# Two transformer blocks on one core: twelve of sixteen experts computed for 128 slots each

## What was changed

The stream order becomes gate, up, down for every expert, 6 chunks each, and all loops of the stage are unrolled. Four experts (`DENSE`) are computed for all 256 tokens as before, twelve (`ROUTED`) for 128 slots each. While expert 0 is multiplied, the chip counts each expert's tokens, ranks them (expert 0 first, then those with more than 128 tokens, then by index), and writes the number of each one's first chunk to `first_chunk`. SP reads it into a register for each of 15 experts and loads chunks from there. PE builds `ranked` (a token's place in each routed expert), DVE `sel` (token by slot) and `selt` (slot by token), 0/1 matrices. The tokens' inputs are turned and split (`utok_hi`, `utok_lo`), and for each pair of routed experts PE gathers 2 x 128 columns by matmuls with `sel` into `pair_x`, in four pieces. A routed expert has the slots stationary and the weights moving: 4 x 24 matmuls of 256 columns (`slot_rows`) and 2 x 12 of 512 (`slot_down`). Its hidden rows are weighted by `slot_w`, turned and split; its output is split (`slot_y`) and scattered by 16 matmuls with `selt` into banks 4 to 7, which gather the sum of all twelve; it is added to `h` once, at the end. `sq` lends its space to `slot_out`. The diff, cut to its core:

```diff
-    out += gate(0) + upx(0)
-    for e in range(1, EXPERTS):
-        out += gate(e) + dnx(e - 1) + upx(e)
-    out += dnx(EXPERTS - 1)
+    for e in range(EXPERTS):
+        out += gate(e) + upx(e) + dnx(e)
...
@@ SP
+            sp.wait_ge(*routed("dve", "experts_known"))
+            for x in range(1, EXPERTS):
+                chunk = sp.value_load(first_chunk[0:1, x - 1:x], min_val=I_MOE, max_val=expert_at(EXPERTS - 1))
+                for c in range(6):
+                    i = expert_at(x) + c
+                    sp.wait_ge(s("lo_ready"), i - RING + 1)
+                    sp.dma_start(raw[:, i % RING, :], W[bass.ds(chunk + c, 1)].rearrange("a p c -> (a p) c"))\
+                        .then_inc(s(f"raw_loaded{i % RING}"), 16)
...
@@ PE
+            def dense_down(x, j):
+                for m, half in ((0, 0), (2, 0), (0, 1), (1, 0), (1, 1), (2, 1), (3, 0), (3, 1)):
+                    pe.wait_ge(s("moe_hid"), 2 * x + half + 1)
+                    for k in (2 * half, 2 * half + 1):
+                        ins = three(...)
...
+            for x in range(DENSE):
+                for c in range(4):
+                    dense_rows(x, c)
+                    if x == 0 and c == 0:
+                        turn_combine()
+                        count_tokens()
+                    elif x == 0 and c == 1:
+                        spread_first()
+                        read_experts()
+                        turn_places()
+                    elif x == 0 and c == 2:
+                        rank_tokens()
+                if x >= 2:
+                    for j in range(2):
+                        spread_places(4 * (x - 2) + j, j)
+                dense_down(x, 0)
+                if x == 1:
+                    turn_inputs()
+                elif x == 2:
+                    for j in range(2):
+                        spread_places(2 + j, 2 + j)
+                elif x == 3:
+                    weigh_slots()
+                    for c in range(3):
+                        gather(0, c)
+                dense_down(x, 1)
+            gather(0, 3)
...
+            for r in range(ROUTED):
+                for c in range(4):
...
+                    slot_rows(r, c)
+                if r == 0:
+                    for b in range(4, 8):
+                        mm(ps[:, b, :], sel[:, 0, 0, :], zero[:].to_broadcast([P, 512]), start=True, stop=False)
+                else:
+                    for half in range(2):
+                        scatter(r - 1, half)
+                turn_slots(r)
+                if p + 1 < PAIRS:
+                    for c in (2 * (r % 2), 2 * (r % 2) + 1):
+                        gather(p + 1, c)
+                for j in range(2):
+                    slot_down(r, j)
...
@@ ACT, a routed expert
+                split(c0 + RING)
+                product(c0 + 1)
+                fn(slot_sg, ps[:, 0, :], ACT.Silu).then_inc(s("moe_silu"), 1)
+                for c in (1, 2):
+                    split(c0 + c + RING)
+                act.wait_ge(s("slot_turned"), r + 1)
+                fn(slot_hi, ps[:, 2, :].rearrange("p (f s) -> p f s", f=4), ACT.Copy).then_inc(s("moe_hi"), 1)
+                if p + 1 < PAIRS:
+                    for c in (2 * (r % 2), 2 * (r % 2) + 1):
+                        gathered_high(p + 1, c)
+                split(c0 + 3 + RING)
+                for j in range(2):
+                    product(c0 + 4 + j)
+                    fn(slot_y[0][:, 512 * j:512 * j + 512], ps[:, 2 + j, :], ACT.Copy).then_inc(s("y_hi"), 1)
+                    split(c0 + 4 + j + RING)
...
@@ DVE, a routed expert
+                for c in range(3):
+                    split(c0 + c + RING)
+                dve.wait_ge(s("chunk_used"), c0 + 4)
+                stt(slot_mid, ps[:, 1, :], slot_w[:, r:r + 1], slot_sg, ALU.mult, ALU.mult).then_inc(s("moe_gated"), 1)
+                tt(slot_lo, ps[:, 2, :].rearrange("p (f s) -> p f s", f=4), f32(slot_hi), ALU.subtract).then_inc(s("moe_hid"), 1)
+                if p + 1 < PAIRS:
+                    for c in (2 * (r % 2), 2 * (r % 2) + 1):
+                        gathered_low(p + 1, c)
+                split(c0 + 3 + RING)
+                for j in range(2):
+                    tt(slot_y[1][:, a], ps[:, 2 + j, :], f32(slot_y[0][:, a]), ALU.subtract).then_inc(s("y_lo"), 1)
+                    split(c0 + 4 + j + RING)
```

More of the change, by code:

```diff
@@ L168 @@
 NCONST_B = _at
+CONST_M = {}
+_at = 0
+for _n, _k in (("upto", 128), ("count", 128), ("own", 1), ("chunk", 1), ("order", 16)):
+    CONST_M[_n] = (_at, _k)
+    _at += _k
+NCONST_M = _at
 def shape_constants():
@@ L205, in shape_constants @@
     put(b, CONST_B, "recip", np.broadcast_to(rec.reshape(1, -1), (P, 1024)))
+    m = np.zeros((P, NCONST_M), f)
+    put(m, CONST_M, "upto", (p[:, None] <= p[None, :]).astype(f))
+    put(m, CONST_M, "count", np.arange(P, dtype=f)[None, :])
+    put(m, CONST_M, "own", p.astype(f)[:, None])
+    put(m, CONST_M, "chunk", (I_MOE + 6 * p).astype(f)[:, None])
+    put(m, CONST_M, "order", np.where(np.arange(EXPERTS) == 0, -2.0 * EXPERTS - 8, EXPERTS - np.arange(EXPERTS)).astype(f)[None, :])
     tl = np.linspace(0.0, 1.0, T, dtype=f)[:, None]
@@ L323, in program @@
         y = alloc(stack, "y", [KT, T])
[L324 removed]
+        with ExitStack() as st:
+            sq = alloc(st, "sq", [KT, T])
+        slot_out = alloc(stack, "slot_out", [2, D], F32R)
         std = alloc(stack, "std", [T])
@@ L448, in bcol, with mcol, flat, piece_bank @@
             return conb[:, c0:c0 + n]
+        def mcol(name):
+            c0, n = CONST_M[name]
+            return conm[:, c0:c0 + n]
+        def flat(x):
+            return x.rearrange("p a t -> p (a t)")
+        pair_x = ((xhi, xlo), (uhi, ulo))
+        slot_sg, slot_mid = flat(sg[:])[:, 0:DE], flat(hmid[:])[:, 0:DE]
+        ranks = flat(hmid[:])[:, 0:2 * EXPERTS + EXPERTS * EXPERTS]
+        slot_hi, slot_lo = (flat(x[:])[:, 0:DE].rearrange("p (f s) -> p f s", f=DE // P) for x in (ehi, elo))
+        slot_y = [slot_out[:, i, :] for i in range(2)]
+        def piece_bank(p, c):
+            return (0, 1, 3, 2)[c] if p == 0 else c % 2
         ug, vg = gm[:, 0], gm[:, 1].rearrange("p (t a) c -> p t (a c)", t=TT)
@@ L1076, in _ @@
[L1076 to L1091, removed]
@@ new lines, in _, with slot_rows @@
+            pe.wait_ge(*routed("dve", "slot_w_ready"))
+            gather(0, 3)
+            def slot_rows(r, c):
+                i, bank = expert_at(DENSE + r) + c, c // 2
+                weights_ready(i)
+                sl = i % RING
+                o = ps[:, bank, (c % 2) * 256:(c % 2 + 1) * 256]
+                x0, x1 = (x[:, :, (r % 2) * P:(r % 2 + 1) * P] for x in pair_x[r // 2 % 2])
+                for k in range(KT):
+                    if c == 0 and r % 2 == 0 and k % 2 == 0:
+                        pe.wait_ge(s("x_lo"), 4 * (r // 2) + k // 2 + 1)
+                    w0, w1 = (w[:, sl, k * 256:(k + 1) * 256] for w in (whi, wlo))
+                    ins = three_rows(mm, o, x0[:, k, :], x1[:, k, :], w0, w1, k == 0, k == KT - 1)
+                used(ins)
@@ new lines, in turn_slots, with scatter @@
+            def turn_slots(r):
+                pe.wait_ge(s("moe_gated"), 2 * DENSE + r + 1)
+                for f in range(4):
+                    ins = nc.tensor.transpose(ps[:, 2, f * P:(f + 1) * P], slot_mid[:, f * P:(f + 1) * P], ident)
+                ins.then_inc(s("slot_turned"), 1)
+            def scatter(r, half):
+                pe.wait_ge(s("y_lo"), 2 * r + half + 1)
+                for k in range(4 * half, 4 * half + 4):
+                    o = ps[:, 4 + k // 2, (k % 2) * T:(k % 2 + 1) * T]
+                    for q in range(2):
+                        ins = mm(o, slot_y[q][:, k * P:(k + 1) * P], selt[:, r, :], start=False,
+                                 stop=r == ROUTED - 1 and k % 2 == 1 and q == 1)
+                    if r == ROUTED - 1 and k % 2:
+                        ins.then_inc(s("scattered"), 1)
@@ L1110, in _ @@
+            for half in range(2):
+                scatter(ROUTED - 1, half)
+            for c in range(4):
+                sum_part("final", 0, c, y)
         @block.scalar
@@ L1515, in expert_high @@
[L1515 to L1516 removed]
+            def expert_high(x, j):
+                act.wait_ge(s("moe_weighted"), 2 * x + j + 1)
                 fn(ehi[:, 2 * j:2 * j + 2, :], hmid[:, 2 * j:2 * j + 2, :], ACT.Copy).then_inc(s("moe_hi"), 1)
[L1519 to L1523 removed]
```

387 lines of the change are left out of this document (284 added, 103 removed).

## The program it belongs to

```python
grp_p = softmax(t @ wr_g + br_g)                      # 4 groups, t is (256, 1024)
grp_w, grp_idx = top_k(grp_p, 1)
in_grp = the 4 expert logits of the chosen group
top_l, top_e = top_k(in_grp, 2)
top_w = softmax(top_l) * grp_w
combine = (256, 16) matrix: top_w at the two chosen experts, else 0
hid = silu(einsum('td,edf->etf', t, w_gate)) * einsum('td,edf->etf', t, w_up)   # f = 512
out = einsum('etf,efd->td', hid * combine.T[:, :, None], w_down)
```

## Baseline

| | us |
|---|---|
| median of 3 runs | 1921.66 (1920.54 to 1923.59) |
| profiled execution | 1925.99 |
| its span, first to last instruction | 1924.2 |
| mean granted TensorE clock | 0.959 of full |
| PE busy / DVE / ACT | 1802.9 / 1183.5 / 751.1 |
| weight splits: DVE L1563 x237, ACT L1121 x237 | 542.7, 452.0 |

### Profiler output for the unedited kernel

One profiled execution on the slowest core, in us unless ns is written; L12 is line 12 of the kernel. 1 busy time (PEld: TensorE's weight loads), 2 busy tenths in 40 slices (PEclk: granted clock), 3 DMA queues, 4 the chain that ended last, 5 costly groups with the idle time before them and its releaser, 6 DMA issues.

```text
span 1924.2 us, 32664 instructions
## 1 busy us (share of the span) xinstructions
PE 1802.9 (94%) x13596; PEld 1696.6 (88%) x13596; DVE 1183.5 (62%) x1567; ACT 751.1 (39%) x855; POOL 10.9 (1%) x24
## 2 busy tenths in 40 slices
PE   6899669999998999999999999998999999999998
PEld 6889447899997768999999988888899999999997
DVE  6577883676777575455654666645466555665555
ACT  1222253455333224663333554433334334344342
POOL 0000000000000000000100000000000000000000
PEclk8899788999999999999988999998899999999999
DMA  8255421266674212445644432332244545545552
GB/s 316 96 197 194 155 89 47 105 245 254 252 255 166 88 66 88 153 177 216 236 153 153 167 140 89 110 133 110 103 182 174 196 176 187 182 174 196 176 185 76
DMA packets 43581, 310.74 MB, mean 161 GB/s; under 512 B 5240, under 2 KB 5625, under 8 KB 6953
## 3 DMA queue, kind: packets, MB, share of 16 engines
q1 hardware_dynamic: 41904, 302.80, 43.5%
q0 software_dynamic: 1200, 5.58, 0.9%
q10 hardware_dynamic: 392, 1.12, 0.2%
HBM read 308.44 MB, written 1.05 MB: 161 GB/s over the span
## 4 chain that ended last, share of the span: by engine, by line
PE 79%; DVE 14%; ACT 3%; issue 3%; DMA 1%; ACTq 0%; SPq 0%; DVEq 0%
PE ps L534 22%; PE ps L536 21%; PE ps L535 21%; DVE macc L1575 3%; DVE wlo L1563 2%; ACT whi L1121 2%; PE ps L658 1%; PE ps L589 1%; PE ps L590 1%; PE ps L591 1%; PE ps L607 1%; PE ps L547 1%; PE ps L645 1%; DVE y L1618 1%; DVE small L1727 1%
## 5 line engine op out<-in xcount | busy, mean ns | idle before, releaser
L1563 DVE TENSOR_TENSOR wlo<-raw,whi 128x2048 fp32r<-128x2048 f32 x237 | 542.7, 2291 | 395.0 <-ACT whi L1121 394.0
L534 PE MATMUL ps<-uhi,whi 128*128 128x256 f32 x2496 | 720.2, 289 | 16.1 <-DVE ulo L1605 4.2
L535 PE MATMUL ps<-uhi,wlo 128*128 128x256 f32 x2496 | 712.5, 285 | 0.0
L536 PE MATMUL ps<-ulo,whi 128*128 128x256 f32 x2496 | 712.0, 285 | 0.0
L1121 ACT ACTIVATE whi<-raw 128x2048 fp32r<-128x2048 f32 x237 | 452.0, 1909 | 310.8 <-PE ps L536 291.1
L534 PEld LDWEIGHTS ps<-uhi,whi 128*128 128x128 f32 x2496 | 484.7, 194 | 26.1 <-issue 18.2
L535 PEld LDWEIGHTS ps<-uhi,wlo 128*128 128x128 f32 x2496 | 485.0, 194 | 0.9 <-issue 0.7
L536 PEld LDWEIGHTS ps<-ulo,whi 128*128 128x128 f32 x2496 | 484.6, 194 | 0.0
L534 PE MATMUL ps<-hid_hi,whi 128*128 128x256 f32 x512 | 145.2, 284 | 2.1 <-ACTq L1294 1.6
L534 PE MATMUL ps<-ehi,whi 128*128 128x256 f32 x512 | 144.5, 282 | 0.0
L536 PE MATMUL ps<-hid_lo,whi 128*128 128x256 f32 x512 | 144.1, 282 | 0.0
(11 more groups left out here) (368 smaller groups left out, 2052.6 us busy)
## 6 DMA issues: line engine op xcount, KB each, us to landing
raw<-weights_in SPq DMA_DIRECT2D x277, 1024.0 KB, 4.8
mstart<-mod_start_in SPq DMA_DIRECT2D x4, 2048.0 KB, 19.7
w1c<-cmp_w_in POOLq DMA_DIRECT2D x1, 2048.0 KB, 12.6
h<-x_in SPq DMA_DIRECT2D x1, 1024.0 KB, 7.6
ctx<-ctx_in SPq DMA_DIRECT2D x1, 1024.0 KB, 18.5
y<-decay_in ACTq DMA_DIRECT2D x1, 1024.0 KB, 4.8
out<-y SPq DMA_DIRECT2D x4, 256.0 KB, 2.5
conb<-const_b_in POOLq DMA_DIRECT2D x1, 656.0 KB, 7.2
```

The lines of the kernel that those rows point to most:

```text
L534: mm(o, w0, x0, start=first, stop=False, **kw)
L535: mm(o, w1, x0, start=False, stop=False, **kw)
L536: return mm(o, w0, x1, start=False, stop=last, **kw)
L1563: tt(wlo[:, sl, :], raw[:, sl, :], f32(whi[:, sl, :]), ALU.subtract).then_inc(s("lo_ready"), 1)
```

## Expected

PE's matmuls bound the old kernel; next, a 22.8 us load loop per routed expert. Dense end 1500.1, seam 1.9, ten experts 228.5, last two 22.5 + 23.7: last scatter 1776.7, span 1788.0; forecast 1788, range 1764 to 1825.

## Measured

The edit saved 6.2% of the run time.

The changed kernel takes **1804.72 us** (median of 4, 1797.62 to 1808.83); beside it the kernel before took 1922.62, so the ratio is 0.9375 with an interval of 0.9354 to 0.9396. The forecast was 1788, in a range of 1764 to 1825: sign and range held, and the saving is 118 us where 134 were said. The narrower band that the forecast itself gave (22 to 24 us an expert, 1778 to 1802) was missed: the time lies between it and the 1806 to 1815 of rival 2. The profiled execution took 1808.83 us, 4.1 above the median, as that of before did; its span is 1807.0 where the working came to 1788.0. The 19 us between these two are what has to be found.

What follows compares the result with a forecast made beforehand.

Steps and rivals of the forecast that it cites:

- rival 2: Routed experts: PE's idle 2 us halves the clock once an expert, +1.5 to 2.3 us each, 1806 to 1815; 15%.
- What bounds before: Expert stage of the kernel before: PE's matmuls bind, 288 of 256 columns, 34.39 us an expert.
- PE's sum: Routed expert: PE's matmuls, scatter, gather and transposes sum to 21.0 us, against 34.4 before.
- Rival 3: Routed down: a 512-column matmul costs 0.43 us, PE 25.9 an expert, 37 us more, 1825; 5%.
- The loop through the ring: Routed experts: loop through DVE, load, splits and gather takes 22.8 us, longer than PE's 21.0, so it binds.
- The wait before the transposes: Routed expert: PE waits 1.9 us before `turn_slots`, put down to DVE's `slot_mid`.
- the load as a constant: Routed loop: each load takes 4.96 us from DVE's release to ACT's start, taken from one QKV row.
- the prediction's own sign of being wrong: Routed part: wrong if the clock falls, ACT never waits for DMA, or PE waits elsewhere; clock 1.00 expected after 1500.
- the last step: End of the span: what follows the last routed `silu` was worked out as 29.0 us.
- The dense part: Four dense experts from 1342.5: 137.6 us plus 1.5, 3.3, 5.4 and 9.8, ending at 1500.1.
- Rival 4: Routed part: clock stays at 1.2 GHz, about 40 us an expert, 206 us more, 1994, slower than before; 3%.
- rival 5: Routed part: register-addressed loads land late or unrolled code starves a queue, 26 to 33 us an expert, 1830 to 1910; 5%.

Runs made afterwards that it cites:

- e6: Changed kernel with a fourth raw buffer in the routed part and `slot_mid` ahead of VectorE's split of the chunk two ahead; 1773.98 us, ratio 0.9216.
- e1: Changed kernel with only `slot_mid` moved ahead of VectorE's split of the chunk two ahead; 1777.84 us, ratio 0.9233.
- e5: Changed kernel with a fourth raw buffer for the routed part, in y's space, order of work kept; 1781.06 us, ratio 0.9253.
- e4: Changed kernel with 2400 one-element memsets on idle GpSimd during the routed experts, so that their code is fetched; 1798.74 us, ratio 0.9342.
- e8: Changed kernel with routed loads from fixed chunks, no wait for the ranking and no register loads; 1800.33 us, ratio 0.9367.
- e3: Changed kernel loading only 8 KB instead of 1 MB per chunk from the second routed expert on; 1784.73 us, ratio 0.9270.
- e7: Fourth buffer and `slot_mid` first, plus seam pieces ahead of the last split and first down halves ahead of those needing `elo`; 1767.02 us, ratio 0.9185.
- e2: Changed kernel with four unread plain float32 matmuls ahead of the transposes in each routed expert but the first; 1797.86 us, ratio 0.9345.

## Afterwards

### Why the prediction was right, and where it was 17 us short

**What bounds before, and PE's sum: right.** 21.0 us worked out, 21.1 to 21.3 where PE alone is the bound (e6). The part that no row had, the single-pass matmul with 512 columns, was taken as 0.225 between 0.215 and 0.43; in the changed kernel they start 0.23 to 0.24 us apart:

```profile
1594.72 0.39 PE L619 MATMUL ps<-whi,ehi 128*128 128x512 f32 x1
1594.96 0.40 PE L620 MATMUL ps<-wlo,ehi 128*128 128x512 f32 x1
1595.19 0.39 PE L621 MATMUL ps<-whi,elo 128*128 128x512 f32 x1
```

That is the time of two matmuls of 256 columns, and 24 x 0.009 = 0.2 us an expert more than was said. Rival 3 (0.43) falls. The Trainium skill, TensorE: Matmul & The Clock Gate, section Back-to-back issue gap, has about 216 ns for 512 warm columns as the gap of a single matmul, and 131 ns as measured in a sustained stream. The stream here has 234, above both, and the measurement decides.

**The loop through the ring: right to 0.1 us** for an undisturbed turn (22.84), and that it, not PE, sets the routed part: e1 and e5 each break it at another place and gain 24 to 27 us. The wait before the transposes was said to be 1.9 us; in the seven undisturbed distances the profile books 0.6 to 1.5.

**The step that failed is the load as a constant.** The loop was closed with 4.96 us for every load, from one row of QKV and a median of 4.8, while the line's own maximum, 8.8, stood beside it. In a loop that is closed through one load, an expert pays for each late load in full, and the median is no measure of that. Ten of the 30 loads that ScalarE waited for took 5.5 to 6.8 us from release to start. The sentence that loads "don't delay each other" holds 3 us apart where no instruction packet is near (median 4.8), but something else delays them, and a late load delays the next (5.4). The price: the four long distances sum to 104.4 where 4 x 22.8 = 91.2 were worked out, so 13.2 more, of which at most 4 x 1.7 = 6.8 is half clock; the other seven were 3.0 us shorter than worked out, for a net of 10.2.

**Rival 2, the clock, was half right,** and the prediction's own sign of being wrong, a clock that falls after 1500, came. The rival had it fall in every routed expert; it fell in four of twelve, at waits that a late load had made longer than 2.1 us, and once more in the closing stretch. But the length of the wait is no rule. In e4 it fell behind 2.14 us and not behind 2.22 and 2.78, in e8 behind 1.87 and not behind 2.25; and e3 and e5 have one wait of 1.41 us at the same place, with 0.50 behind it in e3 and 1.00 in e5:

```profile
1738.80:1742.20 3.40, 3.40 (x9) 2.63 (x9) 2.29 (x1) 0.77 (x1) 0.00 (x0) 0.50 0.00 0
```

```profile
1738.80:1742.20 3.40, 3.40 (x15) 2.76 (x16) 2.29 (x1) 1.32 (x2) 0.00 (x0) 1.00 0.52 212
```

From 1782.6 to 1789.4 the last expert's down ran at 0.50, behind and within waits of 1.41 and 1.41 us, at most 3.4 us of PE work, and what follows the last `silu` took 34.7 us; in e1, e5, e6 and e7, where the clock stayed at 1.00 up to the last matmuls and the first of these two waits is gone, it took 30.3 to 30.8. With 29.0 worked out, the last step was 1.3 to 1.8 us short, and the rest of the 5.7 is the clock and that wait. The warning of the Trainium skill, in the same page's section HAM oscillation — how this bites in real kernels, fits in part: matmul work between waits lost clock. But the page has it lost in every burst, and here it was 3.4 us at half speed four times in 261 us.

**The dense part: right to some 3 us.** Two `silu` each of experts 1 to 3 (first half), and a wait for `elo`:

```profile
1391.75 0.60 ACT L1759 ACTIVATE sg<-ps 128x512 f32<-128x512 f32 x1 [3.78 <-PE ps L615]
1429.62 0.60 ACT L1759 ACTIVATE sg<-ps 128x512 f32<-128x512 f32 x1 [3.76 <-PE ps L615]
1466.60 0.60 ACT L1759 ACTIVATE sg<-ps 128x512 f32<-128x512 f32 x1 [3.78 <-PE ps L615]
...
1449.76 0.39 PE L613 MATMUL ps<-ehi,whi 128*128 128x256 f32 x1 [0.62 <-DVE elo L2513]
```

Expert 0, from its first `silu` at 1351.69, took 40.1 (34.4 + 3.3 + 1.6 = 39.3 said), expert 1 took 37.9 (34.4 + 1.6 + 1.6 = 37.6 said), expert 2 took 37.0 (34.4 + 1.1 + 1.0 = 36.5 said). The waits for `elo` sum to 4.2 (5.4 said), the seam waited 2.0 (1.9 said). Of the 3 us, 0.6 lay ahead of the stage, and 1.7 is clock: the half-clock stretch at expert 0, 1338.7 to 1345.5 in the kernel before, went on to 1349.1. Only the profiled execution of the changed kernel has it that long; in the eight other variants it lasts 6.8 to 6.9 us.

**Rival 4 and rival 5: no.** The clock was 0.97 on average over the routed part, and e8 shows the register loads hidden, as the working had them.

**What stays open.** Why late loads are late is supported, not shown, beyond the 8 KB packets of e4. When the clock falls is open too. And some 10 us of scatter in the unchanged part ahead of the experts was not looked into.

### What to carry to other kernels

Where a loop closes through a transfer, write it out link by link as here, then ask what it costs when that transfer is late, and take the distribution of its landings, not the median. A loop of 22.8 us over work of 21.0 isn't cured by less work: take a link out, by one more buffer or by putting the short instruction that others wait for ahead of the long one that nobody awaits; the latter was one moved line and 27 us. After such a cut, look for the next loop at once (here 21.7), because it stands close behind.

### What the runs showed of the hardware

- One 16 KB instruction packet in the first 4 us of a 1 MB load goes with a landing 1.0 us later (median 5.8 against 4.8 us), and with 0.6 for the load right behind it; 8 KB packets added by an edit went with 0.4. In the hardware loop of the kernel before there was no such packet, and no load of 68 took over 5.0 us.
- In the changed kernel the granted clock fell to one half for 3.4 us at idle times of TensorE of 2.13 to 3.23 us within otherwise full work, and not after seven of 0.58 to 1.47 us, nor after the 2.01 us at the seam. Other runs show that this is no threshold: it fell behind a single 1.41 us in e3, and not behind 2.25 in e8 or 2.78 in e4. In e2, with matmuls in the gap and waits of up to 1.41 us left, it stayed at 1.00.
- It also fell without any idle time: in seven of the nine changed kernels (not in the changed kernel itself and e7) it stood at one half for 3.4 us right behind the 24 matmuls of 2 columns in expert 3, which take 2.7 us.
- A single-pass matmul of 512 columns costs what two of 256 do: 0.234 us against 2 x 0.118; the wider form brings neither gain nor loss.
